# Attention in head pairs, and four modulation units moved to the expert return

## The diff under test

In attention, steps are now numbered by pairs of heads: steps 2j and 2j+1 are the same query block of an even and an odd head. PE issues the 128-row products of both steps, then both 64-row products; then the flips of the pair before, and then the value products of the pair before that. The values are now multiplied per step, with 128 moving columns, and no longer per head with 512. There are four score banks, four probability buffers and four transposed buffers of one step each. Of the 32 half units of modulation beside attention 24 remain, one or two per pair; eight half units (four units) are loaded at the end of the first expert phase and made by DVE in the return: four before its first chunk and four between the next ones.

```diff
@@ -888,18 +888,30 @@
 
     scale = QK_HEAD ** -0.5
     steps = HEADS * TT
+    pairs = steps // 2
+    FLIP_BANKS = (4, 7)
     with ExitStack() as ctx:
         block, s, stale = ph.open(ctx, "scores", "v", "neg", "exped", "rsum", "probs", "flipped", "pt_ready", "pv", "out_high", "out_low",
                                   *BESIDE_SEMS)
         W = on_chip(nc, ctx, "mod_weights", [P, 2, D], F32)
         mod_loaded = (s.mod_loaded_0, s.mod_loaded_1)
-        tiles = [2 * MOD_FIRST + k for k in range(2 * MOD_ATTENTION)] + [MOD_TILES + k for k in range(2 * MOD_AHEAD)]
-        E = on_chip(nc, ctx, "probs", [P, 3, S], F32)
-        pt = on_chip(nc, ctx, "probs_t", [P, 2, TT, S], F32)
+        tiles = [2 * MOD_FIRST + k for k in range(2 * MOD_ATTENTION)] + [MOD_TILES + k for k in range(2 * MOD_SHIFT)]
+        E = on_chip(nc, ctx, "probs", [P, 4, S], F32)
+        pt = on_chip(nc, ctx, "probs_t", [P, 4, TT, P], F32)
         top = on_chip(nc, ctx, "top", [P, steps], F32)
         neg = on_chip(nc, ctx, "neg", [P, steps], F32)
         tot = on_chip(nc, ctx, "tot", [P, steps], F32)
         inv = on_chip(nc, ctx, "inv", [P, steps], F32)
+
+        def head_and_block(i):
+            p, r = divmod(i, 2 * TT)
+            return 2 * p + r % 2, r // 2
+
+        def last_step(h):
+            return 2 * TT * (h // 2) + 2 * TT - 2 + h % 2
+
+        def out_bank(h):
+            return m.psum[:, 5 + h % 2, :]
 
         @block.sync
         def _(sp):
@@ -916,41 +928,47 @@
 
         @block.tensor
         def _(pe):
-            def scores(i):
-                h, q = divmod(i, TT)
-                if i >= 3:
+            def two_scores(i):
+                if i >= 4:
                     pe.wait_ge(s.exped, i - 2)
-                half = ROPE * (h % 2)
-                nc.tensor.matmul(m.psum[:, i % 3, :], m.qn[:, h, q * P:(q + 1) * P], m.kn[:, h, :],
-                                 start=True, stop=False)
-                nc.tensor.matmul(m.psum[:, i % 3, :], m.qp[half:half + ROPE, h // 2, q * P:(q + 1) * P],
-                                 m.k_pe[half:half + ROPE, :], start=False, stop=True).then_inc(s.scores, 1)
+                for k in (i, i + 1):
+                    h, q = head_and_block(k)
+                    nc.tensor.matmul(m.psum[:, k % 4, :], m.qn[:, h, q * P:(q + 1) * P], m.kn[:, h, :],
+                                     start=True, stop=False)
+                for k in (i, i + 1):
+                    h, q = head_and_block(k)
+                    half = slice(ROPE * (h % 2), ROPE * (h % 2) + ROPE)
+                    nc.tensor.matmul(m.psum[:, k % 4, :], m.qp[half, h // 2, q * P:(q + 1) * P],
+                                     m.k_pe[half, :], start=False, stop=True).then_inc(s.scores, 1)
 
             def flip(i):
                 pe.wait_ge(s.probs, i + 1)
                 if i >= 2:
                     pe.wait_ge(s.pt_ready, i - 1)
                 for kt in range(TT):
-                    mm = nc.tensor.transpose(m.psum[:, 3 + i % 2, kt * P:(kt + 1) * P],
-                                             E[:, i % 3, kt * P:(kt + 1) * P], m.const("ident"))
+                    mm = nc.tensor.transpose(m.psum[:, FLIP_BANKS[i % 2], kt * P:(kt + 1) * P],
+                                             E[:, i % 4, kt * P:(kt + 1) * P], m.const("ident"))
                 mm.then_inc(s.flipped, 1)
 
-            def values(h):
-                pe.wait_ge(s.pt_ready, TT * (h + 1))
-                if h >= 2:
+            def values(i):
+                h, q = head_and_block(i)
+                pe.wait_ge(s.pt_ready, i + 1)
+                if h >= 2 and q == 0:
                     pe.wait_ge(s.out_low, h - 1)
                 for kt in range(TT):
-                    mm = nc.tensor.matmul(m.psum[:, 5 + h % 2, :], m.vt[:, kt, h * P:(h + 1) * P],
-                                          pt[:, h % 2, kt, :], start=(kt == 0), stop=(kt == TT - 1))
+                    mm = nc.tensor.matmul(out_bank(h)[:, q * P:(q + 1) * P], m.vt[:, kt, h * P:(h + 1) * P],
+                                          pt[:, i % 4, kt, :], start=(kt == 0), stop=(kt == TT - 1))
                 mm.then_inc(s.pv, 1)
 
-            for i in range(steps + 3):
-                if i < steps:
-                    scores(i)
-                if 2 <= i < steps + 2:
-                    flip(i - 2)
-                if i >= 6 and (i - 6) % TT == 0:
-                    values((i - 6) // TT)
+            for j in range(pairs + 2):
+                if j < pairs:
+                    two_scores(2 * j)
+                for i in (2 * j - 2, 2 * j - 1):
+                    if 0 <= i < steps:
+                        flip(i)
+                for i in (2 * j - 4, 2 * j - 3):
+                    if i >= 0:
+                        values(i)
 
         @block.vector
         def _(dve):
@@ -958,58 +976,65 @@
 
             def out(h):
                 dve.wait_ge(s.out_high, h + 1)
-                low_part(nc, m.Hl[:, h, :], m.psum[:, 5 + h % 2, :], m.Hh[:, h, :]).then_inc(s.out_low, 1)
-
-            for i in range(steps + 2):
-                if i < steps:
-                    dve.wait_ge(s.scores, i + 1)
-                    link(nc.vector.tensor_reduce(top[:, i:i + 1], m.psum[:, i % 3, :], AX.X, ALU.max))
-                    nc.vector.tensor_scalar(neg[:, i:i + 1], top[:, i:i + 1], -scale, None, ALU.mult).then_inc(s.neg, 1)
-                if 1 <= i <= steps:
-                    dve.wait_ge(s.exped, i)
-                    nc.vector.reciprocal(inv[:, i - 1:i], tot[:, i - 1:i]).then_inc(s.rsum, 1)
-                if i >= 2:
-                    j = i - 2
-                    h, q = divmod(j, TT)
-                    dve.wait_ge(s.flipped, j + 1)
-                    if h >= 2:
-                        dve.wait_ge(s.pv, h - 1)
-                    nc.vector.tensor_copy(pt[:, h % 2, :, q * P:(q + 1) * P],
-                                          m.psum[:, 3 + j % 2, :].rearrange("p (k n) -> p k n", k=TT)).then_inc(s.pt_ready, 1)
-                if i >= 9 and (i - 9) % TT == 0:
-                    out((i - 9) // TT)
-                if i < len(tiles):
-                    k = i
+                low_part(nc, m.Hl[:, h, :], out_bank(h), m.Hh[:, h, :]).then_inc(s.out_low, 1)
+
+            def inverse(i):
+                dve.wait_ge(s.exped, i + 1)
+                nc.vector.reciprocal(inv[:, i:i + 1], tot[:, i:i + 1]).then_inc(s.rsum, 1)
+
+            def copy(k):
+                dve.wait_ge(s.flipped, k + 1)
+                if k >= 4:
+                    dve.wait_ge(s.pv, k - 3)
+                nc.vector.tensor_copy(pt[:, k % 4, :, :], m.psum[:, FLIP_BANKS[k % 2], :].rearrange("p (k n) -> p k n", k=TT))                    .then_inc(s.pt_ready, 1)
+
+            made = 0
+            for j in range(pairs + 3):
+                if j < pairs:
+                    for i in (2 * j, 2 * j + 1):
+                        dve.wait_ge(s.scores, i + 1)
+                        link(nc.vector.tensor_reduce(top[:, i:i + 1], m.psum[:, i % 4, :], AX.X, ALU.max))
+                        nc.vector.tensor_scalar(neg[:, i:i + 1], top[:, i:i + 1], -scale, None, ALU.mult).then_inc(s.neg, 1)
+                for n in range(2):
+                    if j < pairs:
+                        inverse(2 * j + n)
+                    if 1 <= j <= pairs:
+                        copy(2 * j - 2 + n)
+                for k in range(made, min(3 * (j + 1) // 2, len(tiles))):
                     dve.wait_ge(mod_loaded[k % 2], 16 * (k // 2 + 1))
                     nc.vector.tensor_tensor_reduce(out=W[:, k % 2, :], in0=W[:, k % 2, :], in1=m.c_act[:, :],
                                                    scale=1.0, scalar=0.0, op0=ALU.mult, op1=ALU.add,
                                                    accum_out=m.mod[:, tiles[k]:tiles[k] + 1]).then_inc(s.mod_read, 1)
-            out(HEADS - 1)
+                made = max(made, min(3 * (j + 1) // 2, len(tiles)))
+                if j >= 3 and (j - 3) % TT == 2:
+                    for h in (2 * ((j - 3) // TT), 2 * ((j - 3) // TT) + 1):
+                        out(h)
             dve.wait_ge(s.mod_read, len(tiles))
             modulation_gains(nc, link, m, 0, 2 * MOD_FIRST, 2 * (MOD_FIRST + MOD_ATTENTION))
 
         @block.scalar
         def _(act):
             def out(h):
-                act.wait_ge(s.pv, h + 1)
-                nc.scalar.activation(m.Hh[:, h, :], m.psum[:, 5 + h % 2, :], ACT.Copy).then_inc(s.out_high, 1)
-
-            for i in range(steps + 1):
-                if i < steps:
-                    act.wait_ge(s.neg, i + 1)
-                    if i >= 3:
-                        act.wait_ge(s.flipped, i - 2)
-                    nc.scalar.activation(E[:, i % 3, :], m.psum[:, i % 3, :], ACT.Exp, bias=neg[:, i:i + 1],
-                                         scale=scale, accum_out=tot[:, i:i + 1]).then_inc(s.exped, 1)
-                if i >= 1:
-                    act.wait_ge(s.rsum, i)
```

(52 more changed lines are left out.)

## The program it belongs to

```python
mod = (c_act @ ada_w[i].astype(jnp.float32) + ada_b[i].astype(jnp.float32)).astype(x.dtype)
sh1, sc1, g1, sh2, sc2, g2 = jnp.split(mod, 6, axis=-1)
...
def attend(q_blk):
    s = jnp.einsum('bqhd,bkhd->bhqk', q_blk, k, preferred_element_type=jnp.float32) * scale
    p = jax.nn.softmax(s, axis=-1).astype(v.dtype)
    return jnp.einsum('bhqk,bkhd->bqhd', p, v)
```

## Where the time went without the edit

| | before |
|---|---|
| median of three executions | 3045.27 us |
| lowest and highest | 3044.74 and 3051.67 us |
| the profiled execution's own time | 3045.81 us |
| span of the profile | 3044.0 us |
| PE busy, share of the span | 2905.5 us, 95% |
| DVE busy | 2035.1 us, 67% |
| ACT busy | 1280.5 us, 42% |
| granted PE clock, mean of the core | 0.976 |
| PE and DVE busy in attention, 160 to 200 us | 39.94 and 32.03 of 40 us |
| granted PE clock, 122 to 138 us, and 142 to 160 us | 0.50, and 1.00 |
| mean weight load of a value product in attention | 201 ns |
| mean of a half unit of modulation on DVE in attention | 1302 ns |

### One profiled run, no edit

One profiled execution on the slowest core, in us unless ns is written; L12 is line 12 of the kernel. 1 busy time (PEld: TensorE's weight loads), 2 busy tenths in 40 slices (PEclk: granted clock), 3 DMA queues, 4 the chain that ended last, 5 costly groups with the idle time before them and its releaser, 6 DMA issues. The chain is left out here.

```text
span 3044.0 us, 33511 instructions
## 1 busy us (share of the span) xinstructions
PE 2905.5 (95%) x12948; PEld 2329.1 (77%) x12948; DVE 2035.1 (67%) x2463; ACT 1280.5 (42%) x1525; POOL 339.7 (11%) x109
## 2 busy tenths in 40 slices
PE   5899899989899889999999999999999999999999
PEld 4446777768688777778877888888888788888887
DVE  7685799867688879996566655665057676466621
ACT  4542588734311247784223234444142223354422
POOL 0201000000000100000000001444400000024442
PEclk9899799989999989999999999999999999999999
DMA  6143599823200339993322222222323222322222
GB/s 256 56 154 151 197 361 353 321 111 104 84 20 15 118 145 345 344 373 141 111 83 83 97 93 101 95 99 97 111 104 111 83 95 86 110 83 97 96 97 90
DMA packets 92979, 431.51 MB, mean 142 GB/s; under 512 B 10342, under 2 KB 14855, under 8 KB 66728
## 3 DMA queue, kind: packets, MB, share of 16 engines
q1 hardware_dynamic: 91304, 419.12, 38.4%
q10 hardware_dynamic: 1536, 10.49, 1.0%
HBM read 425.37 MB, written 2.10 MB: 140 GB/s over the span
## 5 line engine op out<-in xcount | busy, mean ns | idle before, releaser
L241 PE MATMUL psum<-h_high,weights_low 128*128 128x512 f32 x1792 | 703.5, 393 | 10.3 <-DVE h_low L370 8.1
L242 PE MATMUL psum<-h_high,weights_high 128*128 128x512 f32 x1792 | 699.7, 390 | 0.0
L243 PE MATMUL psum<-h_low,weights_high 128*128 128x512 f32 x1792 | 699.7, 390 | 0.0
L183 ACT ACTIVATE weights_high<-weights_raw 128x2048 fp32r<-128x2048 f32 x162 | 310.3, 1915 | 693.0 <-PE psum L243 671.1
L187 POOL TENSOR_TENSOR weights_low<-weights_raw,weights_high 128x2048 fp32r<-128x2048 f32 x68 | 315.4, 4638 | 2127.1 <-ACT weights_high L183 2127.1
L370 DVE TENSOR_TENSOR weights_low<-weights_raw,weights_high 128x2048 fp32r<-128x2048 f32 (+1 forms) x102 | 224.8, 2208 | 410.0 <-ACT weights_high L183 215.6
L241 PEld LDWEIGHTS psum<-h_high,weights_low 128*128 128x128 f32 x1792 | 337.3, 188 | 90.6 <-issue 18.3
L243 PEld LDWEIGHTS psum<-h_low,weights_high 128*128 128x128 f32 x1792 | 337.3, 188 | 71.2
L242 PEld LDWEIGHTS psum<-h_high,weights_high 128*128 128x128 f32 x1792 | 337.5, 188 | 70.6 <-issue 0.5
L1762 DVE TENSOR_TENSOR weights_low<-more_raw,weights_high 128x1024 fp32r<-128x1024 f32 x168 | 205.3, 1225 | 21.9 <-ACT weights_high L1404 18.6
L1762 DVE TENSOR_TENSOR weights_low<-weights_raw,weights_high 128x1024 fp32r<-128x1024 f32 x168 | 202.9, 1222 | 10.8 <-ACT weights_high L1404 8.0
(11 more groups left out here) (481 smaller groups left out, 4710.8 us busy)
## 6 DMA issues: line engine op xcount, KB each, us to landing
weights_raw<-in_moe SPq DMA_DIRECT2D x168, 512.0 KB, 5.4
more_raw<-in_moe SPq DMA_DIRECT2D x168, 512.0 KB, 5.3
weights_raw<-in_w_mix SPq DMA_DIRECT2D x76, 1024.0 KB, 4.8
weights_raw<-in_w_ffn SPq DMA_DIRECT2D x66, 1024.0 KB, 4.8
mod_weights<-in_ada_w SPq DMA_DIRECT2D x16, 1024.0 KB, 7.0
mod_weights<-in_ada_w SPq DMA_DIRECT2D x32, 512.0 KB, 3.6
weights_raw<-in_hy_w_in SPq DMA_DIRECT2D x12, 1024.0 KB, 5.0
mod_weights<-in_ada_w ACTq DMA_DIRECT2D x8, 1024.0 KB, 6.9
```

Of the source, the lines that this page charges most:

```text
L183: self.nc.scalar.activation(self.high[:, g % 2, :], self.raw[:, g % 2, :], ACT.Copy).then_inc(self.high_done, 1)
L241: nc.tensor.matmul(out, w[1], rhs[0], start=start, stop=False)
L242: nc.tensor.matmul(out, w[0], rhs[0], start=False, stop=False)
L243: return nc.tensor.matmul(out, w[0], rhs[1], start=False, stop=stop)
```

## Timing with the edit

The edit saved 0.95% of the run time.

The changed kernel takes 3017.87 us (median of four executions, 3016.96 to 3018.93) against 3045.26 us before; the ratio is 0.9905 with a 95% interval of 0.9892 to 0.9917. It is faster by about 27 us, twice the forecast 14 us.

What follows compares the result with a forecast made beforehand. The prediction took PE to bound attention (busy 39.94 of 40 us). It summed -14.7 us for sixteen pairs, -2 us at half clock and +2.5 us in the return to about -14 us: 3031 us, range 3022 to 3041 us.

Steps and rivals of the forecast that it cites:

- Overlap of the two 64-row products: In attention's score products, both heads' 64-row products on opposite array halves take about 1.12 us, 1.1 us less per pair.
- The clock at the start: At attention's start, PE at half clock until about 141 us; its first pairs gain about twice as much, some 2 us more.
- the two 128-row products: In each attention pair, the 128-row score products of both steps were put at 1.81 us.
- The pair: A steady attention pair on PE takes 5.87 us, 0.92 us less than two steps before; sixteen pairs give 14.7 us.
- The value products: In attention, 128-column value products take 0.98 us per step against 0.86 us, 1.96 us per pair.
- Four times as many weight loads: In attention's value products, 128 columns reload weights four times as often, adding 0.25 us per pair.
- The strongest way to the other side: Attention's values paced by 0.20 us weight loads, rotated products not overlapping: near 3072 us; slower by over 0.3% had chance 0.06.
- DVE and the moved units: In attention, DVE with half of a 1.3 us half unit less needs about 4.8 us per pair, staying below PE.
- The return: Four half units fit DVE's 9.08 us idle before the first chunk; the other four, partly in waits, are charged 2.5 us.

## Looking back

### Why the prediction was right in its direction and half its size

The main cause of the measured 27 us is the order in which PE issues the score products of a head pair: two 128-row products, then the two 64-row products on opposite halves of the array. With the four products issued one by one (128, 64, 128, 64 rows) and all else as changed, the time was 3044.76 us, the same as before (ratio 0.9993; its clock rose 28 us after the first score product, in the kernel before 21 us after it). That order pays in three ways; between that kernel and the changed one, attention differs by 28.3 us: 10.6 us of overlap, 11.4 us of clock and 6.3 us of fewer changes between row counts.

- **Overlap of the two 64-row products.** The prediction read it from the retention scores of a later phase and expected 1.12 us for both heads in place of 2.22 us. Measured: 1.06 us. With both heads of a pair on the same half, so that nothing can overlap, a pair took 6.44 us in place of 5.59 us, attention 10.6 us longer and the time 3029.85 us. This step was right. The Trainium skill ("TensorE: Matmul & The Clock Gate", Part 3, Packing small matmuls) states that matmuls on different row groups run at the same time; the trace agrees, with four products of about 0.64 us in 1.1 us.
- **The clock at the start.** This is the step that failed. The prediction took it as given that PE stays at half clock until about 141 us, and counted only that shorter pairs gain twice there, "some 2 us more". But the order itself moves the moment at which the clock rises. In the changed kernel the granted clock was 1.00 from 126 us on, and the first three pairs took 14.8 us where the first six steps had taken 24.2 us: 9.4 us. At full clock, by the durations of the steady part, the work of this stretch takes 14.0 us before (six steps' scores and four steps' flips) and 12.3 us after (the same and the first pair's values), so 1.7 us of that are the shorter pairs and the rest, 7.7 us, is the clock, where the prediction added 2 us. The kernel before, with no other edit than its first two steps' products grouped as 128, 128, 64, 64 rows, had full clock as early (4 us after its first score product) and took 3041.64 us, 4.7 us less; the changed kernel with only its first three pairs issued one by one had it 21 us after and took 3027.95 us, 10 us more. The clock is thus worth some 5 us of the time in the one and, with 3.75 us taken off for the order's own price at full clock, 7.5 us of attention in the other.
- **Fewer changes between 64 and 128 rows.** There are two less in a pair. The prediction did not name them, though its terms held part of what they give: it put the two 128-row products at 1.81 us, which no row of before shows (two apart took 1.90 us) and which is what they took. Measured without any overlap, the pair with grouped products took 6.44 us and the one with products one by one 6.84 us, 0.40 us per pair.

The other terms of the sum:

- **The pair.** It was forecast at 5.87 us and took 5.59 us; sixteen pairs make that 4.5 us. The value products were mis-sized most: 1.96 us forecast for sixteen instructions of 128 columns, from the 0.49 us of four flips, against 1.79 us measured. Four times as many weight loads cost 0.07 us per pair, not 0.25 us. The strongest way to the other side, values paced by their weight loads of 0.20 us, did not come about: the sixteen instructions, each with a load of its own that is 0.19 us long, follow each other every 0.11 us.
- **DVE and the moved units.** The prediction said that DVE, at 4.8 us per pair, stays below PE. It did, but only just (5.09 us of 5.59), and the move was needed for it: with all half units back in attention DVE was busy 38.29 of 40 us, PE waited 6.0 us in thirteen pairs in place of 1.3 us, the clock fell once, and the time was 3026.19 us. The move alone, on the kernel before, gave nothing (3048.49 us, ratio 1.0005), as PE was the bound there (busy 79.88 of 80 us before the move and 79.92 after it). So the order and the move are not two sums that add: the order left DVE so little room that the move pays.
- **The return.** 2.5 us were charged and 1.0 us was paid.
- **The end of attention.** The prediction had no term for it. From the last score product to the next phase's first product it took 13.0 us before (234.90 to 247.91) and 10.4 us after (207.31 to 217.67), 2.6 us less. Before, PE waits there and is at half clock (0.50 from 240 to 244 us) while it makes the last head's value products over all queries; after, only the last two pairs are left and the clock stays at 1.00. With the products one by one this stretch took 9.6 us (239.11 to 248.70), so the gain here does not come from the order of the score products; there a clock that rose some 7 us later than before took about 3.6 us back. No run isolated what else in the change it comes from.

The parts of attention add up: 9.4 us in the first three pairs (six steps), 18.2 us from there to the last score product (144.98 to 234.90 against 135.61 to 207.31), 2.6 us at the end: 30.2 us, less the return's 1.0 us.

### What to carry to other kernels

Where two heads' products need only half of the array's rows, put them on opposite halves and next to each other: here the second was nearly free. Group products of the same row count, and look at the granted clock at the start of each phase: a change of order that seems to move nothing may move the moment at which the clock rises, so a stretch at half clock is not to be taken as given. And price a relief of an engine behind the new order, not behind the old one: the moved half units were worth nothing before and 8.3 us after.

### What was not expected of the hardware

PE can be busy without a gap and yet stay at 1.2 GHz. In the four profiles in which 128-row and 64-row products alternate from the start, the granted clock stayed at 0.50 until about 14, 21, 21 and 28 us after the first score product, with PE busy 4.00 of 4.00 us in the stretches read; in the four that begin with four 128-row instructions in a row it was at 1.00 about 4 us after it. Two of the first four (14 and 21 us) issue the same products in the same order, so the order does not fix the moment alone. Why the alternation holds the clock down, and what ends it, these runs do not show.
